# Which half load of a mixture-of-experts step goes to TensorE unsplit: one in 16 of the 28 few-token steps before, one in 27 of the 28 many-token steps after

### What does this kernel compute?

```python
def swiglu(h, w1, w3, w2):
    return (jax.nn.silu(h @ w1) * (h @ w3)) @ w2

def moe_ffn(h, router, w1, w3, w2):
    ...
    out = jnp.zeros_like(t)
    for e in range(N_EXPERTS):                      # 8, D_FF_EXPERT = 3584, D_MODEL = 1024
        out = out + gates[:, e:e + 1] * swiglu(t, w1[e], w3[e], w2[e])
```

### What was edited?

The set `ex.whole` is another: h1 q = 2 of every many-token step but step 0, which is 27 halves, in place of h1 q = 2 of 16 few-token steps. The buffer of unrounded tokens now holds up to 128 columns of a many-token expert and needs no zeroed part, so the memset and its semaphore go. ScalarE fills it at the many-token experts' gathers (256 elements a partition) instead of the few-token ones' (128).

```diff
 WHOLE_Q = 2
-WHOLE_STEPS = (0, 2, 4, 6)
-LAST_Q = 3
-FEW_K = 2 * WHOLE_Q - 4
+WHOLE_K = 2 * WHOLE_Q - 4
...
-        self.whole = {self.first[("h1", i, 0)] + WHOLE_Q for i in range(STEPS) if is_few(i) and SEQ[i][1] in WHOLE_STEPS}
+        self.whole = {self.first[("h1", i, 0)] + WHOLE_Q for i in range(1, STEPS) if not is_few(i)}
...
-        h_few = mix(2, P)
+        h_whole = mix(2, P)
...
                     m = ex.first[(kind, i, 0)] + q
-                    if m in ex.whole:
-                        half_whole(m, [(h_few[:, k, :], slice(MU * k, MU * k + MU), bank[b][:, :]) for k in range(2)])
-                        continue
...
                     m = ex.first[(kind, i, 0)] + q
+                    if rank(m) is None:
+                        half_whole(m, [(h_whole[:, k, :], slice(MU * k, MU * k + MU), bank[tiles[0][1]][:, :]) for k in range(2)])
+                        continue
                     half(m, rank(m), outs, lambda x: q == 0 and x % 2 == 0, lambda x: q == 3 and x % 2 == 1)
...
-                if e in SMALL and c == 1:
-                    act_e.wait_ge(h_few_zero, 1)
-                    fn(h_few[:, :, 0:FEW], bank[b][:, :].rearrange("p (k n) -> p k n", k=4)[:, FEW_K:FEW_K + 2, 0:FEW], ACT.Copy)
+                if e not in SMALL and c == 1:
+                    fn(h_whole, bank[b][:, :].rearrange("p (k n) -> p k n", k=4)[:, WHOLE_K:WHOLE_K + 2, :], ACT.Copy)
...
-                dve.memset(h_few[:, :, FEW:P], 0.0).then_inc(h_few_zero, 1)
```

More of the change, by code:

```diff
@@ L531, in trunk_kernel @@
         eye_set = sem("eye_set")
-        h_few_zero = sem("h_few_zero")
         gate_ready = sem("gate_ready")
@@ L1132, in inner_few @@
                     m = ex.first[(kind, i, 0)] + q
-                    if m in ex.whole:
-                        half_whole(m, [(h_few[:, k, :], slice(MU * k, MU * k + MU), bank[b][:, :]) for k in range(2)])
-                        continue
                     outs = [(h_hi[:, 2 * q + k, toks], slice(MU * k, MU * k + MU), bank[b][:, :]) for k in range(2)]
-                    half_few(m, outs, lambda x: q == 0 and x == 0, lambda x: q == LAST_Q and x == 1)
+                    half_few(m, outs, lambda x: q == 0 and x == 0, lambda x: q == 3 and x == 1)
                     if kind == "h3" and q == 0:
```

### What did one profiled run look like?

One profiled execution on the slowest core, in us unless ns is written; L12 is line 12 of the kernel. 1 busy time (PEld: TensorE's weight loads), 2 busy tenths in 40 slices (PEclk: granted clock), 3 DMA queues, 4 the chain that ended last, 5 costly groups with the idle time before them and its releaser, 6 DMA issues.

```text
span 1501.4 us, 22229 instructions
## 1 busy us (share of the span) xinstructions
PE 1452.4 (97%) x8407; PEld 1259.6 (84%) x8407; DVE 1262.9 (84%) x1408; ACT 1096.6 (73%) x1306; POOL 94.6 (6%) x48
## 2 busy tenths in 40 slices
PE   7999989999999999999999999999999999999996
PEld 7999969999899998888877877787877887778884
DVE  5887775454588867799999999999999999999996
ACT  5685553333457663678888888888898889898885
POOL 4000000000000000000000031000040000040001
PEclk9999999999999999999999999999999999999998
DMA  9545336555444443999999999999999999999993
GB/s 278 200 148 193 141 142 222 177 188 193 144 169 173 177 158 132 408 359 421 409 421 409 409 405 416 420 421 405 412 413 423 420 409 408 421 416 421 421 421 117
DMA packets 66439, 467.02 MB, mean 311 GB/s; under 512 B 7658, under 2 KB 7894, under 8 KB 11030
## 3 DMA queue, kind: packets, MB, share of 16 engines
q1 hardware_dynamic: 63878, 458.27, 76.2%
q0 software_dynamic: 2400, 7.24, 2.4%
q10 hardware_dynamic: 48, 0.02, 0.0%
HBM read 460.26 MB, written 5.24 MB: 310 GB/s over the span
## 4 chain that ended last, share of the span: by engine, by line
PE 71%; DVE 19%; ACT 6%; issue 2%; DMA 1%; POOL 0%; DVEq 0%; SPq 0%; ACTq 0%
DVE w_lo L654 13%; PE bank L844 9%; PE bank L845 9%; PE bank L846 9%; PE bank L1154 9%; PE bank L1158 9%; PE bank L1155 9%; PE bank L1110 4%; PE bank L1107 4%; PE bank L1119 1%; ACT w_hi L582 1%; DMA ring<-in_w_in 1%; PE bank L1223 1%; ACT w_hi L648 1%; DVE w_lo L590 1%
## 5 line engine op out<-in xcount | busy, mean ns | idle before, releaser
L654 DVE TENSOR_TENSOR w_lo<-arena,w_hi 128x1024 fp32r<-128x1024 f32 x528 | 617.6, 1216 | 28.4 <-ACT w_hi L648 24.4
L648 ACT ACTIVATE w_hi<-arena 128x1024 fp32r<-128x1024 f32 x528 | 533.7, 1053 | 60.2 <-PE bank L1158 56.7
L590 DVE TENSOR_TENSOR w_lo<-ring,w_hi 128x2048 fp32r<-128x2048 f32 x94 | 214.9, 2289 | 128.2 <-ACT w_hi L582 127.1
L844 PE MATMUL bank<-h_hi,w_hi 128*128 128x256 f32 x992 | 283.2, 285 | 1.8 <-DVE h_lo L1748 1.7
L845 PE MATMUL bank<-h_lo,w_hi 128*128 128x256 f32 x992 | 280.6, 283 | 0.0
L846 PE MATMUL bank<-h_hi,w_lo 128*128 128x256 f32 x992 | 280.6, 283 | 0.0
L582 ACT ACTIVATE w_hi<-ring 128x2048 fp32r<-128x2048 f32 x94 | 179.7, 1913 | 105.5 <-PE bank L846 80.0
L844 PEld LDWEIGHTS bank<-h_hi,w_hi 128*128 128x128 f32 x992 | 190.2, 192 | 4.0 <-issue 2.9
L845 PEld LDWEIGHTS bank<-h_lo,w_hi 128*128 128x128 f32 x992 | 190.3, 192 | 0.5
L846 PEld LDWEIGHTS bank<-h_hi,w_lo 128*128 128x128 f32 x992 | 190.2, 192 | 0.0
L1154 PE MATMUL bank<-w_hi,h_hi 128*128 128x512 f32 x448 | 177.3, 396 | 0.0
(11 more groups left out here) (308 smaller groups left out, 2189.9 us busy)
## 6 DMA issues: line engine op xcount, KB each, us to landing
arena<-in_moe_w SPq DMA_DIRECT2D x270, 1024.0 KB, 10.7
ring<-in_moe_w SPq DMA_DIRECT2D x66, 1024.0 KB, 10.7
ring<-in_ffn_w SPq DMA_DIRECT2D x33, 1024.0 KB, 4.8
ring<-in_w_gate SPq DMA_DIRECT2D x32, 1024.0 KB, 4.8
ring<-in_w_in SPq DMA_DIRECT2D x15, 1024.0 KB, 6.4
ring<-in_w_branch SPq DMA_DIRECT2D x8, 1024.0 KB, 4.7
ring<-in_w_out SPq DMA_DIRECT2D x8, 1024.0 KB, 4.8
x_tok<-in_x SPq DMA_DIRECT2D x2, 512.0 KB, 4.2
```

The costliest lines, as they stand in the source:

```text
L590: nc.vector.tensor_tensor(w_lo[:, m % LO, :], raw, w_hi[:, m % HI, :].bitcast(F32), ALU.subtract)\
L648: nc.scalar.activation(half_hi[:, r % AHEAD, :], raw_of(n)[:, HALF * (m % 2):HALF * (m % 2) + HALF], ACT.Copy)\
L654: eng.tensor_tensor(half_lo[:, r % AHEAD, :], raw_of(m // 2)[:, HALF * (m % 2):HALF * (m % 2) + HALF], half_hi[:, r % AHEAD, :].bitcast(F3 ...
L844: pe.matmul(out_, a[0], b[0], start=start, stop=False)
```

### How fast was the old version?

| what | value |
|---|---|
| median of three runs | 1502.58 us |
| profiled execution: its own time | 1503.12 us |
| its span, first to last instruction | 1501.4 us (1.7 us lie around it) |
| expert steps | about 630 to 1490 us of the span |
| mean granted TensorE clock over the span | 0.993 |

### Did it help?

The edit cost 1.1% of the run time.

The changed kernel takes 1518.29 us (median of five runs, 1517.18 to 1519.17) against 1502.58 before (here also five runs, with the same median): 1.0107 times as long, 95% interval 1.0095 to 1.012. The forecast was 1516.7 us in a range of 1507 to 1522. The profiled executions stand 15.0 us apart (1518.14 and 1503.12) where the sum of terms was 14.1.

A forecast was written before the change was run, and what follows sets the result against it. PE was taken to bound heavy runs, DVE light runs without a whole half. 9.7 + 3.0 + 2.9 - 1.2 - 0.3 = 14.1 us on 1503.12, less 0.54 for the median: 1516.7 us, range 1507 to 1522.

The forecast's parts named there:

- (a): Heavy runs: each of 27 whole halves adds 0.36 us of PE time, +9.7 us, bounds 3.2 to 12.4.
- (c): Ordinary light runs losing their whole half: +0.27 us there and +0.11 in the heavy run behind, together +3.0 us.
- (b): Heavy runs: 27 splits fall away on ACT and DVE, worth nothing in an ordinary heavy run.
- (e): Slice 1 behind slice 0: the split that falls away does count, 3 x -0.42 = -1.2 us.
- (d): Slice 0 at positions 3, 5, 7: one more split in ACT's row, 3 x 0.97 = +2.9 us.
- (g): Small work: ACT's token copy moves to many-token gathers, 0; the memset ahead of the first steps, 0 to -0.1 us.
- (f): The ends: first few-token step -0.6 us, last step +0.3, together -0.3 us.
- (h): Loads: SP's wait rises from 54.7 to 100 to 170 us, at a cost of 0.
- the first (DVE's relief decides): Rival: DVE's 11 fewer splits let light runs start with more in hand; faster, 1495 to 1499 us; 6%.
- The second: Rival: it cancels, whole halves in heavy runs overlapping at 1.5 us; +2.0, 1504.6 us; 5%.
- the fourth: Rival: PE's 0.36 is real but light runs hold 12.42 us; 1513 us, counted with the forecast.
- the third: Rival: loads become late, 27 x 0.5 to 27 x 1.5 us more, 1525 to 1557 us; 6%.

The follow-up runs named there:

- the one with both sets: Kernel before's 16 few-token whole halves plus the changed kernel's 27 many-token ones, each with its own buffer: 1514.19 us, ratio 1.0093.
- the repeat: The changed kernel measured once more with no edit, on another chip: 1517.31 us, ratio 1.0089.
- the four fastest kernels: Kernel before with whole halves in all few-token steps (0.997), or with `lower` earlier and 16 whole halves (0.9956), none (0.9958) or slice 0's alone (0.9963).
- the early `lower`: Many-token step's `lower` one place earlier in DVE's order: on changed kernel 1500.45 us, on kernel before 1495.78, without whole halves 1497.63.

### Why was the prediction right, point by point?

*(a) 27 x 0.36 in heavy runs: right.* 17.40 became 17.76, 17.29 became 17.76 to 17.78 (0.11 of it is term (c)). Both bounds of the 0.36 were needless: the dense operand costs the same 1.72. (What the prediction calls a cold first matmul is not a lower clock, which is granted at 1.00 in these runs: the first matmul behind a wait takes 0.50 us of the chain, the next ones 0.23.)

*(b) Relief in heavy runs is worth nothing: right,* and shown from both sides by the kernel with no whole half and by the one with both sets.

*(c) Ordinary light runs, +3.0: too small by 1.2.* Light runs of slices 2, 4 and 6 add 1.9, 0.3 and 1.0 us, and some 1.0 lies in the heavy runs behind them, beyond their 0.36. The step that missed most is slice 2, costed at 12.42 to 12.69: at positions 3 and 5 it came out at 13.09. The chain there holds a piece that I hadn't asked for, the two masks of the next gather:

```profile
937.15 0.68 DVE qk_raw L2234
937.83 4.54 DVE w_lo L651 x4
942.37 0.39 DVE arena L2104 x2
942.76 5.68 DVE w_lo L651 x5
948.44 0.61 DVE act_lo L2207
```

Before, the same 0.39 was there, in the 0.59 us that DVE had to spare in a light run with a whole half (it was busy 12.22 of 12.42 at 932.64). The price of a light run without one had been taken from 1392, where no masks are made. Slice 6 at position 5 is the other miss, 12.97 us: its product comes 1.41 us after the run's start (1281.12 to 1282.53) and not 1.14, as in term (e).

*(d) Slice 0 at positions 3, 5, 7, 3 x 0.97: 3 x 0.80.* ACT did set the end. (the earlier trace rows lie at position 5, not 3.) The miss of 0.17 goes for the most part with term (g), where I put ACT's copy of the few-token tokens (0.26, some 0.15 from start to start) at nothing. It is gone from this very stretch: the four result copies end 7.17 us after the run's start (1098.86 less 1091.69) and not 7.30 (1092.75 less 1085.45). Elsewhere no run of the trace shows a price for it.

*(e) Slice 1 behind it, -0.42 each: right,* 12.69 for 13.11, and back at 13.09 when no half is whole.

*(f) The ends:* the first few-token step gave -0.7 (-0.6 said): its run went from 14.36 to 13.53, and 0.11 came back in the heavy run behind it. The last steps gave +0.1 (+0.3 said) up to ACT's last five splits, which begin 14.57 us after the start of the last many-token w2 (1480.02 to 1494.59) and not 14.46 (1464.93 to 1479.39). From that start to the end of the span it is 36.3 us against 36.5 before, and 37.0 in the repeat, so the sign of this small term stays open.

*(h) The loads: right.* SP's stops were put at 100 to 170 us and are 106.3; nobody waits. The cap on gains was right too: the four fastest kernels lie within 0.14% of one another, 4 to 9 us below the kernel before, three of them wait for loads, and in the fourth DVE is busy throughout.

The rest of the 15.0 us, some 0.7, lies ahead of the first expert step, in code that isn't changed, where that execution's granted clock was lower (0.86 and not 0.91 in 600 to 620, 0.77 and not 0.84 in 620 to 630); in the repeat the first light run started 0.1 us earlier than before.

Of the rivals, the first (DVE's relief decides) counted DVE's splits rightly and looked for their worth in the wrong place. One sign that I named for it, a light run near 11.8 us, does exist, but it takes a shorter stretch in program order, as the early `lower` shows, not relief elsewhere. The second needed whole halves at 1.5 us (1.72 measured), the fourth light runs that hold 12.42 (12.69 and more), and of the third no sign came; its lower time is added up wrongly, since 27 x 0.5 on top of 1516.7 is 1530 and not 1525. What the profile was to show all came, but for ACT's waits: I looked for them at the splits (67 to 85 us), where they fell to 64.3, and they stand at the silu.

The occupancy rule of the Trainium skill ("Perfetto Trace Analysis", Identifying the Most-Contended Engine) would have had DVE's 11 fewer splits gain, as the prediction reads it. Against that reading stand the changed kernel, with DVE 14 us less busy and 15 us slower, and the kernel with h3 q = 2 whole, with equal occupancy and 5.7 us slower.

### What carries over to other kernels?

Cut a long stage into its alternating parts before asking what bounds it: an engine's spare time is worth something only in the part where that engine is last, and buffers that are full already can't carry it over. Once it is last everywhere, as in the kernel without whole halves and with the early `lower`, its amount of work counts again. Where a queue is in order, count what stands between the two instructions on the chain; moving one instruction by one place took some 16 to 18 us back here, with every engine's work unchanged. And take the price of a case from a sibling only after looking at what else stands in that sibling's stretch.

### What did the runs show of the hardware?

PE's clock falls after it has waited, but not each time. In the changed kernel with the early `lower`, PE waits 1.9 us for ACT in slice 0 at position 5, and the next 3.9 us run at 0.56 of the full clock, between the two levels of 1.2 and 2.4 GHz; a light run of 14.82 to 15.06 becomes one of 16.44:

```profile
1083.16:1094.92 11.76, 9.20 (x43) 6.97 (x42) 9.81 (x11) 11.37 (x15) 0.00 (x0) 1.00 1.01 419
1094.92:1098.78 3.86, 3.86 (x10) 3.05 (x11) 3.86 (x5) 3.82 (x6) 0.00 (x0) 0.56 1.01 422
```

In the changed kernel itself the same wait of 1.9 us, in a stretch of the same length with the same PE work, leaves the clock at full:

```profile
1091.69:1103.45 11.76, 9.21 (x43) 6.96 (x41) 9.80 (x11) 11.36 (x15) 0.00 (x0) 1.00 1.02 421
1103.45:1106.76 3.31, 3.23 (x14) 2.37 (x14) 3.04 (x5) 3.30 (x5) 0.00 (x0) 1.00 1.03 428
```

The other place is the heavy run behind slice 5, where PE has waited 2.2 us: 19.36 us at a clock of 0.91 in one of three cases of the changed kernel, and 18.99 in one of three of the kernel before (17.4 in the other two), so that the two cancel in the comparison of the traces. Such a fall costs 1.2 to 1.7 us in the traces here, the run that it falls in and its neighbour taken against the same runs at full clock, and up to four of them come in the expert steps of an execution. It may well be much of the spread from run to run; that isn't shown.

```profile
820.99:839.98 18.99, 18.99 (x84) 15.66 (x82) 16.28 (x17) 14.47 (x17) 1.63 (x1) 0.91 1.02 392
1261.76:1281.12 19.36, 19.36 (x82) 15.28 (x81) 15.04 (x15) 13.45 (x17) 1.58 (x1) 0.91 1.01 366
```
